# Two products of a ones matrix behind every slot of the first three phases of a decoder trunk

## The chip, the cores and the metric

One core of a Trainium2 chip. The metric is the time of one launch in microseconds on the device; lower is better. Everything is float32.

## The reference

Two layers over 256 tokens of width 1024, then a final RMS norm. The first layer mixes with attention (8 latent heads and 8 block heads behind one input projection), the second with a conformer convolution (GLU, a causal depthwise convolution of 31 taps, layer norm, SiLU). Behind each mixer stands the same feed-forward with a very large table of experts, and this sets most of the kernel's time:

```
q = (xc @ w_q).reshape(128, 8, 2, 128)                 # per 128 tokens: 8 heads, two half keys
s = einsum('thcd,hcnd->thcn', q, subkeys)              # 128 scores per half
s_top, i_top = top_k(s, 16)
cand = s_top[:, :, 0, :, None] + s_top[:, :, 1, None, :]
best, pos = top_k(cand.reshape(128, 8, 256), 16)       # 16 of 256 sums: 16 experts per token and head
g = softmax(best)
act = gelu(einsum('td,thkd->thk', xc, u_tab[idx]))
y = einsum('thk,thkd->td', g * act, v_tab[idx])
```

Each token so reads 128 rows of u and 128 of v, 1024 words each.

## The kernel before

**Phases and slots.** There are four phases: two layers, each with two tiles of 128 tokens. A phase is cut into four groups of 32 tokens. Within a group, 4 heads x 32 tokens fill the 128 partitions; two head sets of 16 experts each give 32 slots a group, 128 slots a phase, 512 slots in all. One slot handles 128 experts' rows: u and v lie side by side in a table, so a slot's gather moves 128 x 8 KB = 1 MB into one of seven buffers, the ring.

**A slot's path.** GpSimd waits until a ring buffer is free (`ring_free`) and issues the gather (line 638). When it has landed, DVE multiplies the u half with the normalised input and sums (line 1723, `dots`). ScalarE takes the GELU and spreads the weight into a 128x32 matrix (`weigh_slot`, the helper line 1117). TensorE (`add_slot`) then multiplies this matrix with the v half in four column tiles of 32 and adds into `ypsum`: four products, eight matmul records. The last of them frees the ring buffer. `ypsum` is two banks of 512 columns; group G adds into the first 256 columns (DQ) of bank G % 2 (`y_of`), after `seed` has put the residual there. The other 256 columns of each bank are used only ahead of the loop, by the first tile's output product. ScalarE takes a finished group out (`take_group`) once two slots of the next group have been added.

**What stands beside the slots.** All engines run their instructions in an order written out by hand. Behind `add_slot(n)` TensorE gets the share of other work that belongs to slot n. In the first phase it is the rest of the first tile's head queries and scores, the second tile's attention, and its output product in halves (`mix_out`, slots 87 to 90). In phases 2 and 3 (p = 1, 2) it is the convolution of a tile (`beside_conv`): input turned at slot 4, GLU products at slots 6 to 36, three channel blocks' taps as diagonal products at slots 30 to 75 with five more on DVE, turns at 78 and 83, and the output product in halves at slots 85, 86, 90, 91 (`conv_out`). From slot 97 of each of these phases on come the next phase's eight heads: queries (16 matmuls of 256 columns over two slots), a turn, scores (`beside_heads`). Each waits on TensorE for what it reads, and since the engine works in order, the next slots' sums wait behind it. The last phase (p = 3) has almost nothing beside its slots; behind nine of its last slots stand four products of the ones matrix (`BUSY_SLOTS`, line 1105). A product of float32 operands is two records, each with a weight load.

The weights of the heads and of the convolution are loaded by SyncE on a queue of its own during phases 1 to 3, when their rooms become free.

Of the kernel before, what the change touches and what calls it, by code (L numbers as in the profile page):

```python
# [6 lines left out]
P = 128  # L7
# [20 lines left out]
PHASES = LAYERS * TILES  # L28
CHUNK = 512
# [10 lines left out]
GROUP_SLOTS = PER_GROUP * TOPK  # L40
# [4 lines left out]
DQ = D // QUAD  # L45
# [176 lines left out]
def build(nc, x_in, pos_in, cols_in, const_in, mask_in, w_in, w_uq, w_ukv, w_out, c_in, c_out, c_bout,  # L222
# [4 lines left out]
    with ctx:  # L227
        def sb(name, words, dt=f32):
            return ctx.enter_context(nc.sbuf_tensor(name, [P, words], dt))
# [21 lines left out]
        def row(b):  # L251
            return ring[:, b * 2 * D:(b + 1) * 2 * D]
# [92 lines left out]
        ones = sb("ones", P)  # L345
# [52 lines left out]
        ypsum = ctx.enter_context(nc.psum_tensor("ypsum", [P, D], f32))  # L398
# [2 lines left out]
        spsum = ctx.enter_context(nc.psum_tensor("spsum", [P, CHUNK], f32))  # L401
        banks = [ctx.enter_context(nc.psum_tensor(f"bank{b}", [P, CHUNK], f32)) for b in range(BANKS)]
        banks += [qpsum, tpsum, spsum]

        def y_of(G, j):

            return ypsum[j * QT:(j + 1) * QT, G % 2 * CHUNK:G % 2 * CHUNK + DQ]
# [235 lines left out]
        def _(pe):  # L643
            def mm(o_, l, r, start, stop, **kw):
                return nc.tensor.matmul(o_, l, r, start=start, stop=stop, **kw)  # L645
# [212 lines left out]
            def beside_attention(s):  # L858
                if s == 0:
                    for H in range(QUAD):  # L860
                        pe.wait_ge(first_in[H], first_parts[H] * 16)
                    early_queries(1)
                if s == 1:
                    early_turn(1)
                if s == 2:
                    early_scores_of(1)
                for h in range(HEADS):
                    heads_at(h, s - REST_SLOT[h])
                if s == 5:
                    latents(1)  # L870
                if s in (8, 11):
                    queries(1, (s - 8) // 3)
                if s in (14, 17):
                    keys_values(1, (s - 14) // 3)
                if s == 18:
                    turn_moba(1)
                if s == 21:
                    turn_queries(1)
                if s == 23:
                    turn_keys(1)  # L880
                for q, S in enumerate(PAIR_SLOT):
                    if s == S:
                        scores2(q)
                    if s == S + 3:
                        turn_weights2(q)
                    if s == S + 5:
                        weigh_values2(q)
                if s == 84:
                    turn_outputs(1)
                if s in (87, 88, 89, 90):  # L890
                    mix_out(1, (s - 87) // 2, (s - 87) % 2)

            def beside_conv(t, s):
                if s == 4:
                    pe.wait_ge(hn_ready, t + 1)
                    turn_over(CONV_AT[t], v)
                for i, S in enumerate(GLU_SLOT):
                    if s in (S, S + 2):
                        glu(t, i, (s - S) // 2)
                for i in pe_taps(s - 1):  # L900
                    tap(t, i)
                if s == TAPS_TO:
                    pe.wait_ge(acc_ready, t + 1)
                    emptied(pe, TAPS_JOB[t])
                    turn_over(CONV_AT[t] + J_ACC, part["acc"])
                if s == 83:
                    pe.wait_ge(z_ready, t + 1)
                    turn_over(CONV_AT[t] + J_Z, v)
                if s in (85, 86):
                    conv_out(t, 0, s - 85)  # L910
                if s in (90, 91):
                    conv_out(t, 1, s - 90)

            def gains(p):

                pe.wait_ge(gain_in, 16 * (p + 1))
                for half in range(2):
                    j = NORM_AT[p] + half
                    bank = bank_of(pe, j)
                    mm(bank[:, :], ones[0:1, :], xn[0:1, half * CHUNK:(half + 1) * CHUNK], True, True).then_inc(bank_full[bank_no(j)], 1)  # L920
# [9 lines left out]
            def replicate(G, halves=range(2)):  # L930

                for half in halves:
                    j = rep_jobs(G)[half]
                    bank = bank_of(pe, j)
                    g = G % GROUPS
                    mm(bank[:, :], rep[:, g * P:(g + 1) * P], xn[:, half * CHUNK:(half + 1) * CHUNK], True, True)\
                        .then_inc(bank_full[bank_no(j)], 1)
# [61 lines left out]
            def seed(G):  # L999

                g, t = G % GROUPS, G // GROUPS % TILES
                held(pe, y_taken, G - 1)
                for j in range(QUAD):
                    mm(y_of(G, j), ident[:, g * QT:(g + 1) * QT], xt(t)[:, j * DQ:(j + 1) * DQ], True, False, skip_group_check=True)

            def add_slot(n):

                G, b = n // GROUP_SLOTS, n % RING
                pe.wait_ge(wts_ready, n + 1)
                if n == ALL_SLOTS - 1:  # L1010
                    pe.wait_ge(row_in[b], 16 * (n // RING + 1))
                w = wts[:, n % WTS * QT:(n % WTS + 1) * QT]
                for j in range(QUAD):
                    last = mm(y_of(G, j), w, row(b)[:, D + j * DQ:D + (j + 1) * DQ], False, n % GROUP_SLOTS == GROUP_SLOTS - 1,
                              skip_group_check=True)
                last.then_inc(ring_free, 1)
# [17 lines left out]
            def beside_heads(p, s):  # L1034

                if s == NORM_SLOT[p - 1] - 1:
                    gains(p)
                if s == NORM_SLOT[p - 1] + 1:
                    turn_input(p)
                for h in range(HEADS):  # L1040
                    heads_at(p * HEADS + h, s - head_slot(p, h))
# [45 lines left out]
            for n in range(ALL_SLOTS):  # L1087
                p, s = divmod(n, SLOTS)
                if n % GROUP_SLOTS == 0:
                    seed(n // GROUP_SLOTS)  # L1090
                add_slot(n)
                if p:
                    beside_heads(p, s + SLOTS)
                if p == 0:
                    beside_attention(s)
                if p in (1, 2):
                    beside_conv(p - 1, s)
                for g, at_ in REP_SLOTS.items():
                    if s == at_:
                        replicate(p * GROUPS + g)  # L1100
                if p + 1 < PHASES:
                    beside_heads(p + 1, s)
                elif s == FINAL_SLOT - 2:
                    gains(PHASES)
                if ALL_SLOTS - BUSY_SLOTS <= n < ALL_SLOTS - 1:
                    for i in range(4):
                        mm(qpsum[:, 0:P], ones[:, :], ones[:, :], True, True)
# [839 lines left out]
```

## Time and profile before

| what | value |
|---|---|
| median of 3 runs | 1511.38 us (1510.52 to 1514.79) |
| the profiled execution: its own time, its span | 1511.29 us, 1509.5 us |
| the loop's first three phases | 120.5 to 1183.5 us |
| busy: PE, DVE, ACT, POOL | 70%, 72%, 41%, 39% |
| mean granted TensorE clock | 0.753 |
| moved by DMA | 603 MB, 400 GB/s over the span |

PE is TensorE, PEld its weight loads, DVE VectorE, ACT ScalarE, POOL GpSimd. The time before the loop is the first tile's attention; the loop's slots then go on to the end. A granted clock of 1.00 is 2.4 GHz, 0.50 is 1.2 GHz; values between are mixtures over the stretch. A releaser in brackets names what ended an idle time.

### The profile page before, as it was taken

The numbers are of one execution on the slowest core, as the hardware profiler recorded it, in microseconds if no ns is written. First come the engines' busy times: TensorE is split into PE (matmuls) and PEld (weight loads), VectorE is DVE, ScalarE is ACT, GpSimd is POOL, SyncE is SP. The second block draws the span as 40 slices with busy tenths as digits, with TensorE's granted clock in tenths as the row PEclk, the third lists the DMA queues.
The fourth block names the chain that finished last, engine by engine and source line by source line (L and its number), as shares of the span: only waits on it lengthen the run. The fifth ranks groups of instructions, "written<-read, shape, count | busy, mean of one in ns | idle before, by whom it ended". The sixth has DMA issues, their size and how long they took to land.

```text
span 1509.5 us, 21077 instructions
## 1 busy us (share of the span) xinstructions
PE 1054.8 (70%) x6888; PEld 531.7 (35%) x6888; DVE 1085.8 (72%) x2923; ACT 615.4 (41%) x1856; POOL 594.1 (39%) x517
## 2 busy tenths in 40 slices
PE   9999876777766777666777777676777554444546
PEld 5645432333433454332344455333234311101103
DVE  5448668776645799998656778698786676666784
ACT  2424455552424436554244435354344433233321
POOL 0014344443333455453433345254343444444442
PEclk9999886668877788676887788566789755556557
DMA  9539999999999999999999999999999999999996
GB/s 388 242 144 392 419 419 403 418 415 410 419 422 420 420 408 420 418 414 394 406 420 420 404 419 417 421 415 395 405 420 419 419 419 420 420 420 420 419 418 287
DMA packets 82793, 603.29 MB, mean 400 GB/s; under 512 B 9750, under 2 KB 10518, under 8 KB 12284
## 3 DMA queue, kind: packets, MB, share of 16 engines
q0 software_dynamic: 73872, 536.90, 86.5%
q1 hardware_dynamic: 7852, 64.74, 10.6%
q8 instruction: 54, 0.88, 0.2%
q10 hardware_dynamic: 960, 0.31, 0.1%
q14 instruction: 55, 0.45, 0.1%
HBM read 600.87 MB, written 1.05 MB: 399 GB/s over the span
## 4 chain that ended last, share of the span: by engine, by line
DMA 38%; PE 21%; DVE 19%; issue 13%; ACT 7%; POOL 2%; SPq 0%; DVEq 0%; POOLq 0%; ACTq 0%
DMA ring<-table_dram,idx 37%; PE bank L645 8%; DVE ring L1723 7%; PE ypsum L645 6%; PE qpsum L645 4%; ACT L1117 2%; POOL ring L638 2%; DVE arena L1590 1%; PE spsum L645 1%; DVE topi L1639 1%; ACT wts L1117 1%; ACT gel L1117 1%; DMA ring<-w_in_dram 1%; ACT ring L1117 1%; DVE eq L1640 1%
## 5 line engine op out<-in xcount | busy, mean ns | idle before, releaser
L638 POOL DMA_INDIRECT ring<-table_dram,idx x511 | 591.5, 1158 | 895.6 <-PE ypsum L645 540.9
L1723 DVE CUSTOM_DVE_ANT_0 ring<-xns,ring 128x1024 f32<-128x1024 f32 x512 | 622.2, 1221 | 294.9 <-DMA ring<-table_dram,idx 291.0
L645 PE MATMUL ypsum<-ring,wts 128*32 128x256 f32 x4096 | 424.8, 505 | 414.8 <-ACT wts L1117 413.7
L1117 ACT ACTIVATE gel<-dot 128x1 f32<-128x1 f32 x512 | 103.2, 202 | 718.5 <-DVE dot L1723 717.0
L645 PEld LDWEIGHTS ypsum<-ring,wts 128*32 128x32 f32 x4096 | 96.8, 125 | 659.8 <-ACT wts L1117 606.4
L1117 ACT ACTIVATE wts<-gident,gel 128x32 f32<-128x32 f32 x512 | 164.6, 321 | 17.4
L1117 ACT ACT_TABLE_LOAD x83 | 106.5, 1283 | 5.3 <-issue 3.9
L645 PE MATMUL qpsum<-arena,hT 128*128 128x256 f32 (+1 forms) x416 | 99.9, 416 | 2.9 <-ACT hT L1117 2.4
L645 PE MATMUL qpsum<-arena 128*128 128x128 f32 x372 | 89.4, 380 | 0.0
L1590 DVE SCALAR_TENSOR_TENSOR arena<-arena,cols 128x128 f32<-128x128 f32 x300 | 88.2, 345 | 0.6
L645 PEld LDWEIGHTS qpsum<-arena 128*128 128x128 f32 x372 | 67.9, 259 | 53.2 <-ACT arena L1117 45.1
L645 PEld LDWEIGHTS qpsum<-arena,hT 128*128 128x128 f32 (+1 forms) x416 | 72.6, 195 | 26.4 <-issue 12.0
L645 PE MATMUL bank<-hT,arena 128*128 128x128 f32 x512 | 77.2, 313 | 2.8 <-issue 2.8
L645 PEld LDWEIGHTS bank<-hT,arena 128*128 128x128 f32 x512 | 70.6, 221 | 18.2 <-issue 18.2
L1117 ACT ACTIVATE arena<-ident,cols 128x128 f32<-128x128 f32 x186 | 64.2, 388 | 10.2 <-PE qpsum L645 9.7
L645 PE MATMUL qpsum<-head,hT 128*128 128x256 f32 (+1 forms) x224 | 57.1, 422 | 0.2 <-ACT hT L1117 0.2
L645 PE MATMUL bank<-arena,hT 128*128 128x512 f32 x96 | 51.8, 689 | 7.3 <-issue 7.2
L645 PE MATMUL bank<-arena 128*128 128x64 f32 (+5 forms) x200 | 55.1, 399 | 0.8 <-DVE arena L1542 0.5
L1117 ACT ACTIVATE ring<-spsum 32x256 f32<-32x256 f32 (+1 forms) x121 | 45.2, 374 | 2.5 <-PE spsum L645 0.9
L645 PEld LDWEIGHTS qpsum<-head,hT 128*128 128x128 f32 (+1 forms) x224 | 40.4, 194 | 12.8 <-issue 7.0
L645 PEld LDWEIGHTS bank<-arena 128*128 128x128 f32 (+2 forms) x200 | 36.2, 230 | 20.5 <-issue 15.5
L1723 DVE DVE_READ_ACCUMULATOR2_ANT dot<- 128x1 f32 x512 | 41.6, 81 | 0.0
(199 smaller groups left out, 1039.0 us busy)
## 6 DMA issues: line engine op xcount, KB each, us to landing
arena<-heads_dram SPq DMA_DIRECT2D x12, 1152.0 KB, 9.5
head<-heads_dram SPq DMA_DIRECT2D x8, 1152.0 KB, 9.9
arena<-c_in_dram SPq DMA_DIRECT2D x4, 2048.0 KB, 17.0
ring<-table_dram,idx POOLq DMA_INDIRECT x511, 13.0
ring<-w_in_dram SPq DMA_DIRECT2D x3, 2048.0 KB, 17.9
arena<-c_out_dram SPq DMA_DIRECT2D x6, 1024.0 KB, 7.7
arena<-w_out_dram SPq DMA_DIRECT2D x1, 4096.0 KB, 37.8
arena<-heads_dram SPq DMA_DIRECT2D x1, 3456.0 KB, 16.1
```

Source lines behind the costliest of these rows:

```text
L638: pool.indirect_dma_start(out=row(b), out_offset=None, in_=table[:, :], in_offset=bass.IndirectOffsetOnAxis(ap=idx[R % 2][:, k:k + 1], axi ...
L645: return nc.tensor.matmul(o_, l, r, start=start, stop=stop, **kw)
L1117: return nc.scalar.activation(out_, in_, func, **kw)
L1590: own.did(V.scalar_tensor_tensor(out=acc[:, c, :], in0=uT[:, c, k + t * P:k + (t + 1) * P], scalar=cols[:, C_TAPS + c * TAPS + k:C_TAPS + ...
L1639: own.did(V.max_index(topi_[:, c, 0:8], top_[:, c, 0:8], from_[:, c, :]))
L1640: own.did(V.match_replace(sc2_[:, c, :], top_[:, c, 0:8], from_[:, c, :], low))
L1723: V.tensor_tensor_reduce(out=u, in0=xnr[G % 2], in1=u, scale=1.0, scalar=0.0, op0=ALU.mult, op1=ALU.add, accum_out=dot[:, k:k + 1]).then_i ...
```

## The change

Behind each `add_slot(n)` of the first three phases (384 slots), and ahead of the work that stands beside the slot, TensorE multiplies the 128x128 matrix of ones with itself twice. The products are added into columns 256 to 383 of the bank in which the slot's group adds its sums. Nobody reads these columns, and no semaphore is waited for or signalled. The last phase and everything outside of the loop stay as they are.

```diff
         banks += [qpsum, tpsum, spsum]
+
+        idle_out = [ypsum[:, g * CHUNK + DQ:g * CHUNK + DQ + P] for g in range(2)]
...
                 add_slot(n)
+                if p < PHASES - 1:
+                    for i in range(2):
+                        mm(idle_out[n // GROUP_SLOTS % 2], ones[:, :], ones[:, :], False, False, skip_group_check=True)
                 if p:
                     beside_heads(p, s + SLOTS)
                 if p == 0:
```

## Rows read from the trace of the kernel before

**Rows 1.** The page, 40 slices of the span: granted clock, DMA share, GB/s.
```profile
PEclk9999886668877788676887788566789755556557
DMA  9539999999999999999999999999999999999996
GB/s 388 242 144 392 419 419 403 418 415 410 419 422 420 420 408 420 418 414 394 406 420 420 404 419 417 421 415 395 405 420 419 419 419 420 420 420 420 419 418 287
```

**Rows 2.** By stretches: busy us (x) of PE, PEld, DVE, ACT, POOL; clock; DMA; GB/s.
```profile
120.50:1183.50 1063.00, 785.43 (x5271) 424.84 (x5259) 804.42 (x2137) 481.69 (x1447) 455.58 (x385) 0.78 1.01 413
120.50:135.00 14.50, 13.96 (x173) 8.27 (x162) 12.75 (x49) 4.78 (x17) 8.58 (x7) 1.00 0.95 344
120.50:177.00 56.50, 54.34 (x435) 32.51 (x423) 44.55 (x134) 28.19 (x87) 26.98 (x23) 1.00 1.00 401
235.00:250.00 15.00, 11.13 (x94) 5.07 (x94) 10.77 (x20) 8.32 (x23) 8.49 (x7) 0.73 0.98 374
548.00:566.00 18.00, 15.60 (x128) 10.86 (x128) 17.86 (x46) 10.50 (x31) 10.33 (x8) 0.91 0.99 398
566.00:576.00 10.00, 10.00 (x102) 7.23 (x100) 9.10 (x28) 7.55 (x27) 6.32 (x5) 1.00 1.01 421
684.00:690.00 6.00, 4.57 (x50) 1.89 (x48) 4.02 (x7) 3.31 (x11) 3.64 (x4) 0.91 0.97 348
714.00:728.00 14.00, 12.69 (x62) 4.95 (x63) 5.91 (x11) 2.76 (x11) 7.31 (x6) 1.00 0.98 367
858.00:864.00 6.00, 6.00 (x61) 4.06 (x54) 5.89 (x12) 4.47 (x12) 3.14 (x3) 0.90 0.86 330
1104.00:1183.50 79.50, 66.28 (x440) 39.27 (x432) 56.56 (x141) 39.78 (x122) 34.80 (x32) 0.87 1.01 419
```

**Rows 3.** GpSimd's gathers into the ring: what ended its idle time; landing.
```profile
  PE ypsum L645: 542.2, 267
...
DMA to landing us min/median/max: 5.7/13.0/29.6
```

**Rows 4.** TensorE's last slots, in order: start us, us, what.
```profile
1482.37 2.08 PE L645 MATMUL qpsum<-ones 128*128 128x128 f32 x8
1484.38 1.08 PE L645 MATMUL ypsum<-ring,wts 128*32 128x256 f32 x8
...
1487.93 1.16 PE L645 MATMUL qpsum<-ones 128*128 128x128 f32 x8
1489.02 0.64 PE L645 MATMUL ypsum<-ring,wts 128*32 128x256 f32 x8
```

**Rows 5.** The slots' own matmuls (eight a slot) by stretches: PE busy (x), clock, DMA.
```profile
120.50:1183.50 1063.00, 297.94 (x3072) 0.78 1.01 413
120.50:177.00 56.50, 14.02 (x176) 1.00 1.00 401
714.00:736.00 22.00, 4.92 (x72) 1.00 1.00 390
564.00:577.00 13.00, 3.81 (x48) 1.00 1.01 419
```

**Rows 6.** TensorE near 180 us, in order.
```profile
178.96 0.64 PE L645 MATMUL ypsum<-ring,wts 128*32 128x256 f32 x8 [1.99 <-ACT wts L1117]
184.37 1.08 PE L645 MATMUL ypsum<-ring,wts 128*32 128x256 f32 x8 [4.77 <-ACT wts L1117]
```

**Rows 7.** TensorE, then GpSimd, around 715 us, in order.
```profile
707.11 6.32 PE L645 MATMUL bank<-arena,hT 128*128 128x512 f32 x8 [3.62 <-issue]
...
713.92 3.70 PE L645 MATMUL bank<-arena,hT 128*128 128x512 f32 x8
...
718.61 1.50 PE L645 MATMUL ypsum<-ring,wts 128*32 128x256 f32 x24
721.31 0.64 PE L645 MATMUL ypsum<-ring,wts 128*32 128x256 f32 x8 [1.20 <-ACT wts L1117]
...
714.84 0.94 POOL L638 DMA_INDIRECT ring<-table_dram,idx  x1 [8.19 <-PE ypsum L645]
```

## The prediction

> **What bounds the kernel now.** I began with the slices of the page [rows 1]. From the fifth slice on, the sixteen DMA engines are busy throughout and move about 420 GB/s, while TensorE's granted clock wanders between the two levels, 1.2 and 2.4 GHz. The view by stretches says the same of the three phases that the change touches [rows 2]: 1063 us, DMA share 1.01, 413 GB/s, PE 785 us busy, DVE 804 us, clock 0.78. So no engine is full there on average; the gathered rows and the weights streamed beside them set the pace. The reader should see two sizes in that row. First, 413 against the 420 GB/s of an undisturbed stretch is 1063 x 7/420 = 18 us in which DMA had less to do than it could: all that any change of TensorE can win back in these phases. Second, a clock of 0.78 means that (0.78 - 0.5)/0.5 = 56% of the time was at full clock and 44% at half.
>
> Next came the ring's slack. A gathered row lands 13.0 us after its issue as a median and 5.7 us at best [rows 3]; the difference, 7.3 us, is time in the queue, so TensorE may hand back a ring buffer some 7 us late before DMA runs dry. GpSimd is held back by the ypsum products for 542 us of the run [rows 3], which is mostly this harmless waiting for a buffer. The cushion is thinner where the queue has been drained already. Those places are in [rows 2]: 120.5 to 135 us (344 GB/s), 235 to 250 (374), 548 to 566 (398), 684 to 690 (348), 714 to 728 (367), 858 to 864 (330). They decide what the change does.
>
> **The price of one product.** The kernel already does such products: in the last slots TensorE multiplies the ones matrix four times a slot, as eight matmuls of 128x128 (each float32 product is two records). At half clock they hold the engine from 1482.37 to the next group at about 1484.38, 2.01 us, so 0.50 us a product; at full clock from 1487.93 to 1489.02, 1.09 us, so 0.27 us a product [rows 4]. Two behind a slot cost 0.545 us at full and 1.0 us at half clock. The three phases have 384 slots (3072 records of eight a slot, [rows 5]), so 209 us are added if the clock is full throughout and 384 us if never.
>
> By page figures alone the product is cheaper. The Trainium skill, "FP8 and Floating Point Precision", says that true FP32 takes four passes, and "TensorE: Matmul & The Clock Gate" (Back-to-back issue gap) gives N/2.4 + 2.5 ns for one matmul; an estimate from both is 4 x 56 = 0.22 us a product at full clock, 0.45 us a slot, and the sum below would be some 2 us smaller. The trace's 0.27 us is used.
>
> Nothing waits for these products by a semaphore: the signal that frees the ring buffer is on the slot's last real matmul, ahead of them. They delay only what stands behind them in TensorE's order: the weights' jobs of the slot (projections, turns, taps, GLU) and, through them, the next slot's sums. No DMA, GpSimd or SyncE instruction is added.
>
> **Will the clock rise?** In the last slots the clock went from half to full once four products a slot stood there [rows 4]. With half as many beside other work I expect mostly full clock in the three phases, except behind waits of several microseconds, during which nothing is issued, the added products included, because they stand in order behind a slot that waits. At full clock the work now there is 785 x 0.78 = 613 us; with 209 it is 822 of 1063 us, 77%. Over the whole the work fits; the loss is local.
>
> **Where it does not fit, one by one.**
>
> *The first slots.* From 120.5 to 177 us TensorE is busy all but about 2 us, at full clock [rows 2, 5], for 22 slots. Those get 22 x 0.545 = 12 us of work; 2 us go into the gaps, so it is 10 us late by slot 22. Then come waits of 1.99 and 4.77 us [rows 6] that take up the rest. The queue's slack in that stretch is about 7 us, and none in its first 14.5 us (344 GB/s). I take 10 - 7 = +3 us; ends 0 (cushion holds) and +10 (none).
>
> *The ends of the mixers (slots 84 to 95), three times.* TensorE stands idle for 3.62 us, then runs the output product in halves of eight 512-wide matmuls, and the ring's sums stand behind them: three slots in a row only at 718.61, while GpSimd waited 8.19 us for a buffer [rows 7]. The first phase's output product has the same shape, the third phase is the second's copy. DMA falls to 367 GB/s [rows 2]. From 714 to 736 the engine does nine slots (72 records, [rows 5]) and waits 1.2 us [rows 7]: 9 x 0.545 - 1.2 = 3.7 us later, where there is no cushion. Part of the shortage is filled by the streamed weights, whose queue is its own. +2 us each, +6; ends 0 and 3 x 3.7 = +11.
>
> *The dense slots with GLU and taps.* From 566 to 576 the engine is busy 10.00 of 10.00 us at full clock, right behind a stretch at 398 GB/s [rows 2]: it is catching up. Six slots from 564 to 577 [rows 5] become 3.3 us slower. This happens in both convolution phases, and 858 to 864 (6.00 of 6.00 us busy) is a third such place. +1 us each, +3; ends 0 and +8.
>
> *The heads of the last phase (1104 to 1183.5).* Busy 66.3 us at 0.87 is 57.7 us at full clock; 32 more slots add 17.4, in all 75.1 of 79.5 us, 94% [rows 2, 5]. It fits barely, and the waits in order for ScalarE's copies can no longer be made up. +1.5 us; ends 0 and +4.
>
> *What a fuller clock gives back.* The drained places behind half-clock work, 235 to 250, 684 to 690 and 858 to 864, are short of 420 GB/s by 1.6 + 1.0 + 1.3 = 3.9 us of transfer [rows 2]. DVE is 5.89 of 6.00 us busy in the last and TensorE 0.91 of full clock in the second, so I take half, -2 us. The output half at 707.11 took 6.32 us at half clock against 3.70 us for the next [rows 7]; 2.6 us, twice. But it follows a wait of 3.6 us in which the change issues nothing, so -1 us each, -2. Together -4; ends 0 and the 18 us of all shortfall.
>
> A rule of the Trainium skill speaks for more: "TensorE: Matmul & The Clock Gate" (Why this matters for your kernels) says that gaps between bursts throw the clock back and that sustained work keeps it full. By it alone all 44% at half clock would vanish and the shortfall with it; it is the case called faster below. The trace agrees that the clock falls in gaps, but shows DMA full nearly everywhere the clock was half.
>
> **Sum.** 3 + 6 + 3 + 1.5 - 4 = +9.5 us on the profiled execution's own 1511.3 us (a span of 1509.5 us and 1.8 us around it), which is the median of the runs (1511.4): 1521 us.
>
> **The rivals.**
>
> *Hidden.* The cushion of 7 us takes all, or the losses and the returned clock cancel: within 4.5 us of 1511. For it: DMA share 1.01 over the 1063 us. Against it: the drained places are the very ones where TensorE is late or full. Chance 0.24.
>
> *Faster.* The clock stays full, the late output halves, turns and replications at half clock shorten, and DMA regains a third to a half of its 18 us: 1511 - 7 = 1504 us. It decides once more than 4.5 us net come back, that is, if the drained places were TensorE's slow clock rather than its amount of work. For it: 6.32 against 3.70 us. Against: at 566 to 576 and in the first slots the clock was full already, and only work is added. Chance 0.10.
>
> *TensorE becomes the bound.* The clock does not rise. Then the mean price is 0.56 x 0.545 + 0.44 x 1.0 = 0.75 us a slot, 287 us in all; 785 + 287 = 1072 us exceed the 1063, and of the 278 us now idle a quarter at least are waits in order that can't be filled: 1511 + 9 + 70 = 1590 us. Against it stands the clock's rise in [rows 4]. Chance 0.07.
>
> *The forecast*, +4.5 to +25 us, has 0.59.
>
> **Range and chances.** A measurement of this kernel tells about 0.3% (4.5 us) from no change. Slower by more: 0.59 + 0.07 = 0.66; within: 0.24; faster: 0.10. The ends of the forecast's terms add to +33, and those of the gain to -18; neither comes whole. From 1508, which takes in most of the hidden case, to 1540, I leave out the TensorE-bound case and most of the faster one.
>
> **What would show it.** In the changed kernel's trace: 1536 matmul records of the ones in ypsum, 0.27 us a product; a granted clock of 0.9 or more in the three phases, and 0.5 to 0.6 in most slices of the last, as now [rows 1]; PE busy about 75 to 85% there; DMA below 344 and 367 GB/s in the first slots and at slots 84 to 95, slots 22 and on at their old places shifted by about 3 us, and each mixer's end 2 us further. If the phases 1 to 3 take 1063 us as before, the cushion was enough; if the clock stays near 0.78, the price is wrong; if the drained places vanish, the faster case is true. The prediction fails above all if TensorE's lateness at the drained places isn't what drains them: from 548 to 566 DVE is busy 17.86 of 18.00 us [rows 2].

## The result

The changed kernel takes 1516.3 us (median of 12 runs, 1515.1 to 1519.6) against 1512.4 us (12 runs, 1509.8 to 1514.8): ratio 1.0034, 95% interval 1.0026 to 1.0041, so about +5.1 us (3.9 to 6.2); the two medians alone differ by 3.9 us. The forecast was +9.5 us and slower. The profiled execution is the slowest of its twelve: 1519.57 us, span 1517.8 us, so its trace is 8.3 us longer than the one of before and shows some 3 us of chance beside the change.

The page of the changed kernel, as in [rows 1]:

```profile
span 1517.8 us, 24149 instructions
...
PEclk9999999979889899898998999899999855555557
DMA  9549999999999999999999999999999999999997
GB/s 390 237 152 384 398 419 419 419 391 384 420 423 419 419 401 410 418 414 403 419 420 419 410 418 421 420 406 393 420 414 419 373 418 420 419 419 420 420 420 296
```

The clock is now mostly 0.9 and above up to slice 32 and as low as ever in the last phase. DMA's share is full in both kernels; only the GB/s tell of a loss. Four slices are clearly lower than before: the fifth (398, before 419), the ninth and tenth (391 and 384, before 415 and 410) and the 32nd (373, before 419). Three are clearly higher: the seventh (419, before 403), the 20th (419, before 406) and the 29th (420, before 405).

The changed kernel by stretches, columns as in [rows 2]; the first row is the three phases (1063 us before), the second slots 0 to 21 (before, 120.5 to 179):

```profile
120.30:1195.00 1074.70, 897.51 (x6811) 570.53 (x6806) 806.99 (x2141) 482.10 (x1449) 455.78 (x385) 0.92 1.00 410
120.30:185.40 65.10, 64.82 (x519) 42.90 (x511) 51.07 (x153) 28.88 (x90) 29.90 (x23) 1.00 0.98 386
233.00:250.00 17.00, 14.82 (x119) 8.18 (x117) 12.69 (x25) 10.88 (x30) 7.38 (x8) 0.93 1.01 418
566.00:576.00 10.00, 10.00 (x100) 7.70 (x92) 9.34 (x25) 4.28 (x16) 5.61 (x5) 1.00 0.95 369
717.00:739.00 22.00, 22.00 (x125) 10.09 (x124) 12.61 (x23) 6.72 (x19) 7.08 (x7) 1.00 1.01 417
1110.00:1195.00 85.00, 78.96 (x576) 52.36 (x579) 59.28 (x145) 40.01 (x124) 37.53 (x33) 0.94 0.99 400
1195.00:1490.00 295.00, 138.65 (x998) 30.72 (x994) 209.97 (x520) 93.31 (x292) 127.85 (x118) 0.54 1.01 419
```

A sum comes out of such rows that the prediction used only for the gain: the time in which DMA falls short of 420 GB/s. Before, the three phases are short by 1063 x 7/420 = 17.7 us. Now they are short by 1074.7 x 10/420 = 25.6 us. The difference, 7.9 us, is nearly the 8.3 us by which this execution is longer. Over a whole execution it must come out so, whatever the cause: the page has 603.49 MB moved and 603.29 MB before, and the same bytes take longer by just what the rate falls short. So the sum is no evidence of a cause. Read stretch by stretch it says where the time goes. The rows give the rate in whole GB/s, so a sum over the three phases is good to 1.3 us.

DVE's busy time is the same (804 and 807 us), and TensorE is still idle for 177 us of the 1075. So the added work is not paid as work over the whole but as shortage of DMA at some places. The first 22 slots before, as in [rows 2]:

```profile
120.50:179.00 58.50, 54.38 (x439) 32.55 (x430) 46.32 (x138) 28.81 (x90) 27.50 (x23) 1.00 1.00 402
```

They took 58.5 us, short by 2.5 us; now they take 65.1 us, short by 5.3 us. That TensorE holds the buffers back there is seen on GpSimd, the time that its gathers waited for the ypsum products: from 120 to 177 us before, from 120 to 190 us in the change, and from 120 to 197 us in a kernel of the experiments with four products behind the same 22 slots.

```profile
  PE ypsum L645: 18.1, 11
  PE ypsum L647: 26.9, 17
  PE ypsum L647: 42.4, 18
```

The price, in TensorE's order of time (start us, us, what):

```profile
176.79 0.64 PE L647 MATMUL ypsum<-ring,wts 128*32 128x256 f32 x8
177.36 0.71 PE L647 MATMUL ypsum<-ones 128*128 128x128 f32 x4
177.91 0.61 PE L647 MATMUL spsum<-head,qq 128*128 128x128 f32 x4
```

The two products stand from 177.36 to 177.91, 0.55 us, as priced by [rows 4]. Four products behind a slot, in the kernel that has them behind the first 22:

```profile
177.19 1.16 PE L647 MATMUL ypsum<-ones 128*128 128x128 f32 x8
178.19 0.61 PE L647 MATMUL spsum<-arena,qq 128*128 128x128 f32 x4
```

They hold the engine for 1.00 us, so the third and fourth cost 0.45 us together. Where a slot's sums follow directly, as in [rows 4], four take 1.09 us and two 0.64 us. The group of the ones into ypsum counts 1564 records, 28 of them from before the loop, so 1536:

```profile
L647 PE MATMUL ypsum<-ones 128*128 128x128 f32 x1564 | 300.8, 320 | 1.1 <-DVE ones L1827 1.1
```

### The profile page after: what moved, and what is told of

Same layout as the page of the kernel before. It is cut to its first block, busy times and chain, and to the rows that moved or that the text cites. A ratio compares the mean times of both kernels' runs of the same rounds, so it can differ in the third digit from the quotient of the medians.

```text
span 1517.8 us, 24149 instructions
## 1 busy us (share of the span) xinstructions
PE 1168.7 (77%) x8424; PEld 677.6 (45%) x8424; DVE 1086.1 (72%) x2923; ACT 615.4 (41%) x1856; POOL 594.4 (39%) x517
## 2 busy tenths in 40 slices
DMA packets 82805, 603.49 MB, mean 398 GB/s; under 512 B 9750, under 2 KB 10518, under 8 KB 12284
## 4 chain that ended last, share of the span: by engine, by line
DMA 34%; PE 31%; DVE 17%; issue 10%; ACT 6%; POOL 1%; SPq 0%; DVEq 0%; POOLq 0%; ACTq 0%
DMA ring<-table_dram,idx 33%; PE ypsum L647 14%; PE bank L647 8%; DVE ring L1728 7%; PE qpsum L647 6%; ACT L1122 2%; DVE arena L1595 2%; PE spsum L647 2%; ACT wts L1122 1%; ACT gel L1122 1%; DVE topi L1644 1%; DMA ring<-w_in_dram 1%; PE bank L652 1%; POOL ring L640 1%; ACT ring L1122 1%
## 5 line engine op out<-in xcount | busy, mean ns | idle before, releaser
L647 PE MATMUL ypsum<-ring,wts 128*32 128x256 f32 x4096 | 392.5, 463 | 324.0 <-ACT wts L1122 319.1
L647 PEld LDWEIGHTS ypsum<-ring,wts 128*32 128x32 f32 x4096 | 89.2, 117 | 519.7 <-ACT wts L1122 456.3
L647 PEld LDWEIGHTS ypsum<-ones 128*128 128x128 f32 x1564 | 223.0, 206 | 177.0 <-issue 175.9
L647 PE MATMUL ypsum<-ones 128*128 128x128 f32 x1564 | 300.8, 320 | 1.1 <-DVE ones L1827 1.1
L647 PE MATMUL qpsum<-arena,hT 128*128 128x256 f32 (+1 forms) x416 | 90.8, 391 | 1.0 <-ACT hT L1122 1.0
L647 PE MATMUL bank<-hT,arena 128*128 128x128 f32 x512 | 64.2, 280 | 1.9 <-issue 1.9
L647 PE MATMUL qpsum<-arena 128*128 128x128 f32 x372 | 62.4, 295 | 0.0
L647 PEld LDWEIGHTS bank<-hT,arena 128*128 128x128 f32 x512 | 61.4, 196 | 2.2 <-issue 2.2
L647 PEld LDWEIGHTS qpsum<-arena 128*128 128x128 f32 x372 | 54.7, 212 | 0.0
L647 PE MATMUL qpsum<-head,hT 128*128 128x256 f32 (+1 forms) x224 | 50.0, 385 | 0.2 <-ACT hT L1122 0.2
```

## The experiments

All ratios are to the kernel before, measured together with it. The last column is the ratio's (0.001 is 1.5 us); the difference of the medians is up to 1.4 us away from it. An interval reaches 1 to 2 us to each side, so the order of the values up to 3 us is not settled.

| kernel | products | ratio (95% interval) | us |
|---|---|---|---|
| the change | 2 behind 384 slots | 1.0034 (1.0026 to 1.0041) | +5.1 |
| dense | 2 behind 114 slots | 1.0018 (1.0008 to 1.0029) | +2.7 |
| rest | 2 behind the other 270 | 1.0011 (1.0003 to 1.0020) | +1.7 |
| bfloat16 | 2 cheap ones behind 384 | 1.0004 (0.9995 to 1.0012) | +0.6 |
| four | 4 behind 384 | 1.0235 (1.0219 to 1.0250) | +35.5 |
| before the wait | 24 in all | 1.0001 (0.9992 to 1.0010) | 0 |
| first, four | 4 behind slots 0 to 21 | 1.0065 (1.0051 to 1.0078) | +9.8 |
| rest, four | 4 behind the 270 | 1.0015 (1.0006 to 1.0024) | +2.3 |
| the change again | 2 behind 384 | 1.0033 (1.0020 to 1.0047) | +5.0 |
| first, two | 2 behind slots 0 to 21 | 1.0020 (1.0010 to 1.0029) | +3.0 |
| not the first | 2 behind the other 362 | 1.0020 (1.0010 to 1.0031) | +3.0 |
| middle | 2 behind 330, neither first nor last heads | 1.0012 (1.0003 to 1.0021) | +1.8 |
| heads, four | 4 behind the last 32 of phase 3 | 1.0050 (1.0036 to 1.0064) | +7.6 |

**Dense slots and the rest.** The same two products behind a chosen set of slots, or behind its complement.

```diff
-                if p < PHASES - 1:
+                dense = (0, range(22)) , (0, range(84, 96)), (1, range(24, 36)), (1, range(84, 96)), (2, range(24, 36)), (2, range(84, 128))
+                if any(p == q and s in some for q, some in dense):
```

> Two float32 products only behind the 114 slots where TensorE is full or DMA's queue drained: slots 0 to 21 of the first phase, 84 to 95 of all three, 24 to 35 of the two convolution phases, 96 to 127 of the third phase. Local theory (added work counts where TensorE is late and the queue drained; elsewhere it is hidden or gives a little back): at least the whole loss of the change, +6 to +12 us on the kernel before, ratio 1.004 to 1.008. Rival A, the work costs wherever it stands, in proportion to its amount: 114/384 of 5 us, +1.5 us, ratio 1.001. Rival B, the products only shift TensorE under DMA and the loss comes from something that all 384 bring (writes into the sums' banks, instruction loading): also about +1.5 us.

> Two products only behind the other 270 slots of the first three phases. Local theory: no loss, the fuller clock gives back 1 to 4 us, ratio 0.997 to 1.000. Rivals A and B: 270/384 of 5 us, +3.6 us, ratio 1.0024. If the change's returned clock is worth nothing at all, ratio 1.000.

The three phases of the dense kernel, columns as in [rows 2]:

```profile
120.00:1188.00 1068.00, 825.09 (x5716) 468.80 (x5709) 807.19 (x2140) 480.57 (x1447) 451.16 (x385) 0.81 1.01 412
```

Short by 1068 x 8/420 = 20.3 us, +2.6. The dense set costs 2.7 us, 24 ns a slot; the rest costs 1.7 us, 6 ns a slot. By these values work is four times as dear in the dense set, but the intervals (11 to 38 and 2 to 11 ns) just touch, and neither theory has its numbers: the dense set is less than I expected, and the rest gives back nothing. A theory of plain amount would want 1.5 and 3.6 us; the first value lies within its interval, the second does not.

**Cheaper products.** In place of float32 ones the bfloat16 identity, which the kernel holds anyway.

```diff
-                        mm(idle_out[n // GROUP_SLOTS % 2], ones[:, :], ones[:, :], False, False, skip_group_check=True)
+                        mm(idle_out[n // GROUP_SLOTS % 2], ident16[:, :], ident16[:, :], False, False, skip_group_check=True)
```

> The same 384 slots with two bfloat16 products of the 128x128 identity instead of the float32 ones: one matmul record each instead of two, less than half of TensorE's time, 0.1 to 0.25 us a slot instead of 0.545. Local theory: the cost falls with the time a product takes, so 0 to +2 us on the kernel before, ratio 0.999 to 1.0015, with a granted clock between 0.75 and 0.85. If the number of instructions or of writes into the bank is what costs (rival B), half of the loss or more stays: +2.5 us or more.

TensorE of this kernel in order of time:

```profile
150.85 0.64 PE L647 MATMUL ypsum<-ring,wts 128*32 128x256 f32 x8
151.43 0.28 PE L647 MATMUL ypsum<-ident 128*128 128x128 bf16 x2
151.55 0.39 PE L652 MATMUL tpsum<-ident,qq 128*128 128x128 f32 x2
```

Two products hold the engine from 151.43 to 151.55, 0.12 us in place of 0.55, 46 us over the 384 slots. The ratio is 1.0004, no change that can be told; the mean clock 0.773, against 0.753 before and 0.85 with the float32 ones. The interval ends at +1.8 us. If instructions or writes into the sums' banks were the cost, half of them (two records a slot in place of four) should have left some 2.5 of the 5.1 us. So TensorE's time carries most of the loss.

**Four in place of two.**

```diff
-                    for i in range(2):
+                    for i in range(4):
```

> Four float32 products behind each of the 384 slots, 1.09 us a slot at full clock, 419 us in all. TensorE's work at full clock is then 613 + 419 = 1032 of 1063 us. Local theory: in every stretch with weights' work beside the slots the pace becomes TensorE's and the loss grows far more than in proportion, +40 to +90 us, ratio 1.026 to 1.06. Rival A (in proportion): +10 us, ratio 1.007. The clock should be at 0.95 or more in the three phases.

By stretches, columns as in [rows 2]:

```profile
120.00:205.00 85.00, 85.00 (x689) 59.95 (x682) 58.70 (x166) 38.21 (x113) 28.02 (x27) 1.00 0.95 360
120.00:1221.00 1101.00, 1012.94 (x8332) 714.15 (x8325) 806.56 (x2140) 479.46 (x1447) 451.57 (x385) 0.98 0.99 401
```

The clock is at 0.98, nearly full, and the kernel is 35.5 us slower, a little under the range given. One reason is the price: four products take 1.00 us at most slots and 1.09 where sums follow, some 390 us in all and not 419. Twice the work costs seven times as much: a threshold, no proportion. The shortage is 1101 x 19/420 = 49.8 us against 17.7, +32 us. TensorE is busy 1013 of 1101 us.

**Ahead of a known wait.** Products only where TensorE is about to stand idle, ahead of the convolution's output product.

```diff
-                if p < PHASES - 1:
-                    for i in range(2):
+                if p in (1, 2) and s in (84, 85):
+                    for i in range(8 if s == 85 else 4):
```

> Products only where TensorE is about to wait with nothing issued: four behind slot 84 and eight behind slot 85 of the two convolution phases, ahead of the output product's first half (24 products in all). In the runs that had products at slots 84 and 85 this half took 3.67 us, in those without 6.32 to 6.71 us. Clock theory: the half takes about 3.7 us, the shortfall of DMA at slots 84 to 97 (1.67 and 1.42 us in the kernel before) nearly goes, and the kernel is faster than before by 1 to 3 us, ratio 0.998 to 0.9995. Rival: the shortfall there is DVE's or ScalarE's lateness, or is regained later in any case: ratio 1.000, 0 us.

Here TensorE in three kernels, at the first half of this output product. The change:

```profile
711.30 0.71 PE L647 MATMUL ypsum<-ones 128*128 128x128 f32 x4
713.44 3.67 PE L647 MATMUL bank<-arena,hT 128*128 128x512 f32 x8 [1.43 <-issue]
717.04 0.64 PE L647 MATMUL ypsum<-ring,wts 128*32 128x256 f32 x8
```

The kernel with products outside of the dense slots, so with none at 84 and 85:

```profile
704.46 1.35 PE L647 MATMUL ypsum<-ring,wts 128*32 128x256 f32 x16
709.21 6.71 PE L647 MATMUL bank<-arena,hT 128*128 128x512 f32 x8 [3.40 <-issue]
```

And the one with products there alone:

```profile
710.32 0.72 PE L647 MATMUL ypsum<-ring,wts 128*32 128x256 f32 x8
710.97 2.05 PE L647 MATMUL ypsum<-ones 128*128 128x128 f32 x16
712.86 3.60 PE L647 MATMUL bank<-arena,hT 128*128 128x512 f32 x8
```

The half takes 3.67 and 3.60 us where products stand ahead of it, 6.71 us where none do, 6.32 us in [rows 7]. The other traces say the same with one exception. With float32 products behind slots 84 and 85 the half took 3.60 to 3.67 us, after an idle time of at most 2.60 us; without them 5.37 to 6.72 us, after 3.16 to 3.62 us; behind the bfloat16 ones, idle for 3.40 us, 6.10 and 6.15 us. The exception is the second convolution phase of the dense kernel:

```profile
1072.99 5.17 PE L647 MATMUL bank<-arena,hT 128*128 128x512 f32 x8 [2.12 <-issue]
```

The stretches behind the half, in the kernel with products ahead of the wait alone and then the second one of them before, at which the first stood at 367 GB/s [rows 2]:

```profile
716.00:730.00 14.00, 12.05 (x68) 4.32 (x66) 9.27 (x17) 5.59 (x14) 5.34 (x5) 1.00 1.01 417
1078.00:1092.00 14.00, 11.48 (x57) 4.20 (x56) 8.50 (x17) 5.59 (x14) 5.55 (x5) 0.91 1.01 417
```

```profile
1078.00:1092.00 14.00, 12.80 (x69) 4.80 (x69) 6.43 (x13) 3.34 (x11) 6.37 (x5) 1.00 1.00 376
```

The shortage goes, from 14 x 53/420 = 1.8 us and 14 x 44/420 = 1.5 us to 0.1 us each. The time should fall by about 3 us, ratio 0.998, and it doesn't: 1.0001, interval from 0.9992. The local half of the clock theory is shown, its worth for the whole is not. The three phases of this trace are short by 1065 x 7/420 = 17.8 us, as before:

```profile
120.00:1185.00 1065.00, 792.54 (x5320) 429.81 (x5319) 804.45 (x2137) 481.42 (x1447) 446.94 (x384) 0.78 1.01 413
```

So what is won at the two ends is lost elsewhere in them. One trace can't say whether the products cause that. This kernel's program up to slot 83 of the first convolution phase is that of before, and yet slots 24 to 55 of that phase stand so in its trace:

```profile
551.00:636.00 85.00, 65.06 (x488) 39.38 (x488) 78.80 (x230) 44.49 (x142) 43.93 (x33) 0.80 0.98 393
```

The same slots before:

```profile
548.60:630.50 81.90, 61.92 (x488) 37.48 (x488) 78.90 (x230) 44.26 (x142) 41.09 (x33) 0.83 1.01 414
```

That is 85 x 27/420 = 5.5 us of shortage against 81.9 x 6/420 = 1.2 us from the same instructions. Three more kernels have no products there, those with two and with four behind the first slots and with four behind the last heads:

```profile
550.80:633.40 82.60, 62.10 (x489) 37.62 (x490) 78.95 (x231) 44.35 (x143) 41.60 (x32) 0.83 0.99 403
560.60:642.70 82.10, 63.23 (x488) 37.61 (x488) 78.95 (x230) 44.30 (x143) 45.09 (x33) 0.81 1.00 406
547.00:629.60 82.60, 63.13 (x492) 37.50 (x494) 78.89 (x231) 44.35 (x143) 45.56 (x33) 0.81 1.00 405
```

They are short by 3.3, 2.7 and 2.9 us. So the same instructions lose between 1.2 and 5.5 us at this place, and a shortage of a few microseconds at one place of one trace is no evidence by itself.

**Four behind the first slots, four behind the rest.**

```diff
-                if p < PHASES - 1:
-                    for i in range(2):
+                if p == 0 and s < 22:
+                    for i in range(4):
```

> Four products behind each of the first 22 slots and nowhere else, 24 us of work at full clock where TensorE has about 2 us to spare. Local theory, by the four-fold kernel whose DMA was short by 12.6 us up to slot 22 against 2.7 us before: +6 to +11 us, ratio 1.004 to 1.007. Rival, that what is lost early is regained by the slack of the first phase: +0 to +3 us.

> Four products behind the 270 slots outside of the dense ones. Doubling of the amount where two cost 1.7 us. Local theory: most of it is still hidden, TensorE full for stretches: +3 to +9 us, ratio 1.002 to 1.006, a small part of the 35 us of the four-fold kernel. Rival, cost by number of products wherever they stand: 270/384 of 35 us, +25 us, ratio 1.016.

The first with 88 products, then the second with 1080:

```profile
120.00:197.00 77.00, 77.00 (x623) 53.48 (x622) 53.26 (x157) 29.87 (x91) 22.81 (x23) 1.00 0.94 350
```

```profile
120.00:1187.00 1067.00, 928.40 (x7433) 623.59 (x7437) 804.91 (x2138) 481.02 (x1447) 453.20 (x385) 0.95 1.01 412
```

The 88 cost 9.8 us, the 1080 cost 2.3 us. Slots 0 to 21 now take from 122 to 197 us with TensorE busy 77 of 77 us, and are short by 77 x 70/420 = 12.8 us against 58.5 x 18/420 = 2.5 us before (402 GB/s in 120.5 to 179): +10.3 us, which nothing later gives back. In the other kernel TensorE has 928 us of work in the loop, more than the change's 898, and DMA is short by 1067 x 8/420 = 20.3 us, +2.6. Its 2.3 us are a little under the 3 to 9 expected. This settles the question between place and amount. The 25 us of plain amount are excluded.

**The change a second time.**

> The changed kernel a second time, for a second profiled execution: how much of what differs between the two traces by stretch stays. If the places of loss are fixed (first slots, the first mixer's end, slots 24 to 40 of the first convolution phase, the last heads), each is again short by 1.5 to 4 us more than before. If where the clock happens to fall decides, the first slots stay and the others move. Ratio 1.0034 within 0.001.

```profile
122.40:187.50 65.10, 64.80 (x519) 42.88 (x511) 51.18 (x153) 28.91 (x90) 28.08 (x23) 1.00 0.98 381
1110.00:1196.00 86.00, 79.17 (x579) 52.25 (x582) 60.56 (x146) 40.25 (x124) 37.69 (x33) 0.94 0.99 401
```

The rows are slots 0 to 21 and the last heads. Slots 0 to 21 are short by 65.1 x 39/420 = 6.0 us (the first trace: 65.1 x 34/420 = 5.3; before: 2.5), the last heads by 86 x 19/420 = 3.9 us (first: 85 x 20/420 = 4.0; before: 79.5 x 1/420 = 0.2). These two places are the same in both traces of the change, though each of the two traces is of the slowest execution of its set. The other two places named in the expectation are not the same. The first mixer's end (slots 84 to 95 of the first phase) before, in the change, and in this second trace:

```profile
337.40:377.00 39.60, 31.10 (x160) 12.99 (x164) 28.57 (x73) 10.75 (x32) 13.97 (x13) 0.80 1.01 411
340.20:383.00 42.80, 36.96 (x204) 18.60 (x208) 28.62 (x73) 10.75 (x32) 13.98 (x13) 0.88 0.98 389
344.60:386.30 41.70, 36.22 (x204) 18.26 (x208) 28.62 (x73) 10.76 (x32) 15.61 (x13) 0.89 0.99 401
```

It is short by 0.8, 3.2 and 1.9 us, so +2.4 and +1.1. Slots 24 to 55 of the first convolution phase, in the change and again:

```profile
554.00:637.50 83.50, 74.08 (x620) 51.89 (x624) 78.95 (x231) 44.37 (x143) 36.79 (x33) 0.91 1.00 407
557.00:638.90 81.90, 72.93 (x620) 51.24 (x622) 78.88 (x231) 44.39 (x143) 39.84 (x32) 0.92 1.01 414
```

They are short by 2.6 and 1.2 us, no more than kernels without products there.

**The three parts.** Two products in the first 22 slots; everywhere but there; and without the last heads too.

```diff
-                if p < PHASES - 1:
+                if p == 0 and s < 22:                        # first, two
+                if 22 <= n < (PHASES - 1) * SLOTS:           # not the first
+                if 22 <= n < (PHASES - 1) * SLOTS - 32:      # middle
```

> The change's two products behind the first 22 slots alone (12 us of work at full clock). Four there cost 8.8 us. Local theory with a cushion: the cost is what exceeds the cushion, +2 to +4 us, ratio 1.0013 to 1.0027, the largest single part of the change's 5.1 us. Rival, in proportion to the four: +4.4 us; rival, hidden by the cushion: 0 to +1 us.

> The change without the first 22 slots: two products behind the other 362. Parts add up: +5.1 less the first slots' 3, so +1 to +3 us, ratio 1.0007 to 1.002. If the first slots are the whole loss: 0.

> Two products behind slots 22 of the first phase to 95 of the third, so without the first slots and without the last heads, where DMA was 3.9 us shorter than before in both traces of the change. If that place costs: less than the kernel with the heads by 1 to 3 us, 0 to +1.5 us on the kernel before. If the shortfall there is regained in the last phase: the same +1 to +3 us as with them.

The first slots alone:

```profile
120.00:185.00 65.00, 64.75 (x519) 42.92 (x515) 51.29 (x153) 28.82 (x91) 29.90 (x23) 1.00 0.98 384
```

Short by 65 x 36/420 = 5.6 us, +3.1 on before, and +3.0 are measured. The rest of the slots cost 3.0 together, the middle alone 1.8, so the last heads some 1.2 us; that last difference is within the two intervals, and the next run shows only that this place can cost. The parts add to 3.0 + 1.8 + 1.2 = 6.0 us, the whole is 5.1.

Part of the middle's cost stands in slots 22 to 83 of the first phase, here before, in the middle kernel, and with four products behind the 270 slots:

```profile
179.00:337.40 158.40, 111.23 (x724) 50.57 (x724) 119.02 (x289) 82.37 (x218) 71.09 (x62) 0.69 1.01 414
177.00:337.70 160.70, 127.75 (x977) 76.16 (x976) 117.78 (x285) 81.83 (x218) 71.75 (x63) 0.89 1.00 411
177.30:339.60 162.30, 143.91 (x1224) 98.50 (x1223) 118.15 (x290) 81.96 (x218) 69.86 (x63) 0.98 1.00 408
```

All seven traces with float32 products in these slots have 408 to 412 GB/s there, the six without them 414 to 417, and the bfloat16 kernel 417. That is some 2 us, at a place that the prediction named only for what it would give back.

**Four behind the last heads.**

```diff
-                if p < PHASES - 1:
-                    for i in range(2):
+                if (PHASES - 1) * SLOTS - 32 <= n < (PHASES - 1) * SLOTS:
+                    for i in range(4):
```

> Four products behind the last 32 slots of the third phase alone: 35 us at full clock on top of about 58 us in a stretch of 79.5 us, 93 us, so TensorE is the bound there by 13 us, of which the ring's slack and the next slots, where TensorE is nearly idle, take up some. Local theory: +5 to +10 us, ratio 1.003 to 1.0065. Rival, all regained in the last phase: under +2 us.

```profile
1105.00:1194.00 89.00, 87.47 (x685) 63.46 (x688) 57.05 (x140) 37.68 (x117) 35.99 (x32) 0.99 0.97 380
```

Short by 89 x 40/420 = 8.5 us, +8.3, and 7.6 us are measured, within the range expected. TensorE is busy 87.5 of 89 us. This place costs once its work no longer fits, and the last phase, where TensorE idles half of the time, returns nothing: DMA is full there in every kernel and can't catch up.

## Why the prediction was right, and where it was off

*How near.* The direction is right. The size, +5.1 us, is little more than half of +9.5, and the hidden case, drawn at 4.5 us, lies inside the measured interval of 3.9 to 6.2 us. So the forecast is only just apart from it.

*What bounds the kernel, and the cushion.* Right as far as it was tried: DMA's share stays at 1.00 over the three phases while TensorE is idle for 177 us, and four products behind 270 slots cost 2.3 us. How much of those the ring's slack hid and how much TensorE's own gaps wasn't separated.

*The price.* Right for two, 0.55 us at most slots. The reason given, 0.27 us for each, doesn't hold for four, 1.00 us at most slots.

*The clock.* Right: 0.92 over the three phases, 0.78 before. Busy PE there is 897.5 of 1074.7 us, 84%, within the 75 to 85% given.

*The first slots, +3.* Right in size, +3.0 us, and right in place, but two of its terms were off and cancelled, which is luck. The reckoning was 12 us of work, 2 us of it in the gaps, 10 us late, 7 us of slack. In the traces slots 0 to 21 take 65.1 us with two products and 56.7 to 57.5 us in six kernels that leave them alone (58.5 us in the trace before), so TensorE is some 8 us late and not 10. It costs 3, so the slack took some 5 us and not 7. With four products the slots take 74.5 us: 22 us of work, 17.5 us late, 9.8 us lost, so the slack took nearly 8.

*The last heads, +1.5.* About 1.2 us by the difference of two kernels, which alone is within the noise. Both traces of the change are short by 3.7 to 3.8 us more than before there, so more than 1.5 us isn't excluded.

*The mixers' ends, +6, and the dense slots, +3, less 4 of returned clock.* This net +5 is the mis-sized term. The middle measures +1.8 us. The step that failed is the one on the clock at the output half: I wrote that it follows a wait in which the change issues nothing, and gave it 1 us each. In fact, with the products behind slots 84 and 85, the engine reached the wait later, idled 1.43 us in place of 3.62, and the half took 3.67 us at 2.4 GHz. Which of the two counts, the shorter wait or the work just ahead of it, wasn't separated. From 717 to 739 us, the place of 714 to 736 before, DMA moves 417 GB/s where it moved 390 [rows 5], with TensorE busy 22.00 of 22.00 us and the slots' products among them. So this convolution end got back more than it lost, where the forecast had it lose 2 us before the returned clock. The first mixer's end did lose, 2.4 and 1.1 us in the two traces, as forecast. For the dense slots +3 is not borne out: at 566 to 576 DMA moves 369 GB/s against 421, but over slots 24 to 55 of that phase the two traces of the change, 2.6 and 1.2 us short, lie within the 1.2 to 5.5 us of kernels without products there. That a gain at one place converts into time one for one is not shown, since the kernel with products ahead of the wait alone gained nothing.

*The drained places.* From 233 to 250 us DMA now moves 418 GB/s (374 from 235 to 250 before), as hoped, but slots 22 to 83 of the first phase as a whole lost some 2 us, which the prediction had at nothing.

*The signs.* Records, price and clock came as written. Slot 22 comes 6.4 us later and not 3, and the phases 1 to 3 take 1074.7 us. DMA did not fall below 344 GB/s in the first slots (353 from 120.3 to 135 us) nor below 367 at the convolution end, where it rose to 417.

*The Trainium skill's rule.* The Trainium skill, "TensorE: Matmul & The Clock Gate" (Why this matters for your kernels), has sustained work keep the clock full; the trace agrees, 0.92 and with four products 0.98. The prediction's time for that case, 1504 us, did not come: the four-fold kernel has the highest clock and is the slowest.

*The rivals.* Hidden: nearly as good as the forecast, since the middle is almost hidden. Faster: excluded. TensorE as the bound at a clock that stays low: excluded by 0.92.

No version tried here is faster than the kernel before.

## What to carry to other kernels

Filler products, products whose result nobody reads, cost little where the engine has idle time and the buffer ring has slack (1.7 us for two behind 270 slots, 2.3 us for four). They cost a fifth to nearly a half of their time where the engine is full already (3.0 of 12 us, 9.8 of 22, 7.6 of 33). Price them stretch by stretch and not by the sum.

In a bandwidth-bound kernel the DMA busy share showed little, and the shortage of a stretch, time x (full rate - rate)/full rate, showed where time went. Over the whole execution it equals the lost time by construction and proves nothing. At one place it needs several traces: the same instructions were short by 1.2 to 5.5 us at one place here. Filler ahead of a known wait kept the clock for the burst behind it, but check on the time, not on the burst.

## What the runs showed of the hardware

TensorE's clock rose with float32 filler at 0.55 us a slot (mean of the run 0.85) and hardly with bfloat16 filler at 0.12 us a slot (0.773, before 0.753). An output half, eight matmul records of 512 columns, took 3.60 to 3.70 us at a granted clock of 1.00 and 6.32 us at 0.58 (707.1 to 713.4 us in the kernel before). Two 128x128 products of float32 held the engine for 0.55 us and four for 1.00 us, 0.09 us more where a slot's sums followed. Seven buffers of 1 MB let TensorE be 8 us late over 22 slots for 3 us of lost time, and 17.5 us late for 9.8.
